# Four products of the first stage taken in turn, their operands loaded in quarters

## The chip, the cores and the metric

The kernel runs on all 8 cores of one Trainium2 chip. Each core computes 256 of the 2048 positions of a sequence. The metric is the device time of the slowest core, in microseconds (us). A profiled execution shows the span of every core, from its first to its last instruction; the time of that execution is a little longer than the slowest core's span.

## The reference, cut to what matters

One layer of a streaming encoder: an RMS norm, one combined projection, windowed attention beside a grouped state-space mixer (S5), a gated merge, and a gated convolutional feed-forward. All data is float32. The part around the change is the projection of the S5 input `u`, which each core computes for its own positions and for those of the other cores too:

```python
h = rms_norm(x, norm_mix[l])
z = h @ w_in[l]
q, k, v, u, g = jnp.split(z, splits, axis=-1)
branch_b = s5_mixer(u, lam_re[l], lam_im[l], log_dt[l], ssm_b_re[l], ssm_b_im[l],
                    ssm_c_re[l], ssm_c_im[l], ssm_d[l], w_glu[l], b_glu[l]) @ w_ssm_branch[l]
```

## The kernel before, in words

**How products are made.** Each float32 operand is split in a high part (rounded to the matmul's type) and a low part (what is left), and a product is the sum of three matmuls: high by high (L663), low by high (L664), high by low (L665). ScalarE makes the high part by a copy (L913, a helper that all its activations share), VectorE (L1367) or GpSimd (L610) the low part by a subtraction.

**The first stage.** Fourteen "pre" products (tiles of 128 positions from elsewhere in the sequence, `PRE = 14`) multiply a unit of `x`, transposed (128 x 1024, 512 KB, eight inner blocks of 128), by the eight inner blocks of `wu` (the `u` columns of the projection, 2 MB), in 24 matmuls 512 columns wide. The order is written out by hand: pre 0 to pre 6, then the four "u" products (the core's own positions, `xr_hi` and `xr_lo` by `wu`, 24 matmuls of 260 columns each), then a small product on `rel_in`, pre 7, some small products of the S5 preparation, pre 8, and so on; then keys, queries, values, gates, and the rest of the layer, all by one list of products (`PLAN`, line 49 on).

**Buffers.** Units go through five slots: the raw unit and its low part share one place. Unit `u` may be loaded when TensorE has marked the last use of unit `u - 5`. Products go to four PSUM banks in turn: pre 4 takes the bank of pre 0, and the first "u" product (the eighth in the list) takes the bank of pre 3, which is free when ScalarE has copied that product out (`pre_out`, to `u_tokens`).

**SyncE's queue (L520 to L560)** issues all loads in one order, and each load's transfer runs on the same queue: unit 0, the four quarters of `wu`, `lam`, units 1 to 3, then stage tiles (rows of `x`, 512 KB each, whose squares give the norm) between the units. A load that must wait for a slot holds back all that is behind it. `tiles` (L543) says which stage tiles follow which unit: unit 3: 0 and 1; unit 4: 2 and 3; unit 5: 4 and 5; unit 6: `xe` (the core's own positions, 1.5 MB), then 6; unit 7: 7 and 8.

**ScalarE's order around the change (L1100 on).** After `wu` it makes the high parts of units 1 to 3 and sums squares of stage tiles 0 to 2. Then it follows the list of products. At the fourth entry, pre 3, it first makes the high part of unit 6 (`high(ahead)`), then waits for `xe` and makes `xr_hi`, squares tile 6 (`pre_squares(7)`), takes the root for tiles 3 to 6 (`pre_root(1)`, which waits for VectorE's variance), and then copies pre 3 out.

**VectorE's order.** Low parts of `wu` and of units 1 to 4, small S5 arithmetic between them, low part of unit 5, more S5 arithmetic, low part of unit 6, `xr_lo` (L1426), four steps of a table of powers (L514 to L518), then the variance of tiles 3 to 6 (L1336) and, after ScalarE's root, their reciprocal norm (L1330).

```python
            for u in range(1, UNITS):
                load_unit(u)
                for t in tiles.get(u, ()):
                    if t == OWN_AT - 1:
                        sp.dma_start(xe[:, :, :], A["xe"]).then_inc(xe_in, 16)
                    load_stage(t)
```

Of the kernel before, what the change touches and what calls it, by code (L numbers as in the profile page):

```python
# [16 lines left out]
F32 = mybir.dt.float32  # L17
F32R = mybir.dt.float32r
# [36 lines left out]

UNIT = 8 * P
SLOTS = 5
DVE_UNIT = 1
RAW = 3
WARM_UP = 14  # L60
LOOK = 3
U_AFTER = HALFPRE - 1
STAGES, RING0, RING = 10, 4, 3
# [52 lines left out]
DVE_FROM = PRE + W_GATE - W_K + 1  # L116
DVE_EARLY = HALFPRE + 2
DVE_MID = range(PRE - 1, PRE + 4)
DVE_UNITS = set(range(DVE_UNIT, DVE_EARLY + 1)) | set(DVE_MID) | set(range(DVE_FROM, UNITS))
NUMBER = {(kind, n): g for g, (kind, n, _) in enumerate(PLAN)}  # L120


def product_parts():

    parts = []
    for g, (kind, n, uses) in enumerate(PLAN):
        if (kind, n) == ("out", 0):
            parts += [(g + j, range(4 * h, 4 * h + 4)) for h in range(2) for j in range(2)]
        elif (kind, n) != ("out", 1):
            parts.append((g, range(len(uses))))  # L130
    return parts

# [115 lines left out]
def build(nc, A):  # L248
    with ExitStack() as ctx:
# [20 lines left out]
        def sem(name):  # L270
            return ctx.enter_context(nc.semaphore(name))


        slot_hi, slot_lo = [], []
        for i in range(SLOTS):
            slot_hi += row(8 * K * i, 8 * K * i + 4 * K, (f"unit_hi{i}", [8, P], F32R))
            slot_lo += row(8 * K * i + 4 * K, 8 * K * i + 8 * K, (f"unit_lo{i}", [8, P], F32R))
        slot_raw = [at(f"unit_raw{i}", 8 * K * i + 4 * K, [8, P]) for i in range(SLOTS)]
        R_BB = 8 * K * SLOTS
        R_XE = R_BB + 4 * K  # L280
        R_WU = R_XE + 12 * K
# [118 lines left out]
        xe_in, gain_in, ident_in, lam_in, bc_in, rel_in, params_in = (  # L400
            sem(f"{n}_loaded") for n in ("x", "gain", "ident", "lam", "b_and_c", "rel", "params"))
        stage_in = [sem(f"stage_loaded{i}") for i in range(STAGES + RING)]
        first_half, first_ready = sem("second_unit_first_half_hi"), sem("second_unit_first_half_ready")
        pool_set = sem("pool_constants_ready")
        neg_ready, mask_ready = sem("neg_ident_ready"), sem("group_mask_ready")
        diag_ready = sem("r_diagonal_ready")
# [114 lines left out]
        def _(sp):  # L521
# [13 lines left out]
                    sp.wait_ge(pre_sq, 1 + t - RING)  # L535
                sp.dma_start(stage[stage_of(t)][:, :], A["xn"][t]).then_inc(stage_in[stage_of(t)], 16)

            load_unit(0)
            for i in range(4):
                load_wu(i)  # L540
            sp.dma_start(lam[:, :, :], A["lam"]).then_inc(lam_in, 16)

            tiles = {3: (0, 1), 4: (2, 3), 5: (4, 5), 6: (6,), 7: (7, 8), 8: (9,), 11: (10, 11, 12), 12: (13, 14), 13: (15, 16)}  # L543
            for u in range(1, UNITS):
                load_unit(u)
                for t in tiles.get(u, ()):
                    if t == OWN_AT - 1:
                        sp.dma_start(xe[:, :, :], A["xe"]).then_inc(xe_in, 16)
                    load_stage(t)
                if u == SLOTS:  # L550
                    sp.dma_start(ident[:, :], A["eye"]).then_inc(ident_in, 16)
                if u == SLOTS + 2:
                    sp.dma_start(bcin[:, :, :, :], A["ssm_bc"]).then_inc(bc_in, 16)
                if u == SLOTS + 3:
                    sp.dma_start(relin[0:32, :], A["rel"]).then_inc(rel_in, 16)
                if u == SLOTS + 5:
                    sp.dma_start(params[:, :], A["params"]).then_inc(params_in, 16)
                if U4_UNIT <= u < U4_UNIT + 2:

                    if u == U4_UNIT:  # L560
                        sp.wait_ge(u_ready, 1)
                        sp.wait_ge(nat_st, 16)
                        sp.wait_ge(xn_ready, KD // 2)
                    dst = u4[:, :, :].rearrange("p (k j) n -> p j k n", j=4)
                    for j in range(2 * (u - U4_UNIT), 2 * (u - U4_UNIT) + 2):
                        for t in range(STEP):
                            sp.dma_start(dst[PC * t:PC * t + PC, j], uS[PC * j:PC * j + PC, :, t, :]).then_inc(u4_in, 16)
                if BIAS_UNIT <= u < BIAS_UNIT + 2:


                    hp = u - BIAS_UNIT
                    heads = A["bias_scr"].rearrange("(g h) q r -> h g (q r)", h=2)
                    src = heads[hp][:, CH - 1:CH - 1 + CH * (NREL - 1)].rearrange("g (q r) -> q g r", q=CH)
                    rows = slice(CH * hp, CH * hp + CH)
                    for s in range(2):
                        sp.dma_start(bias[rows, s, :, :], src[:, :, 0:2 * CH]).then_inc(bias_in, 16)
                if u == END_UNIT:
                    sp.wait_ge(h2n_ready, KD)
                    sp.dma_start(gend[:, :], A["norm_end"]).then_inc(end_in, 16)
                if Y_UNIT <= u < Y_UNIT + 4:  # L580

                    j = u - Y_UNIT
                    wait_side_out(sp, ("y", j))
                    src = y4[:, :, :].rearrange("p (k j) n -> p j k n", j=4)[:, j]
                    for t in range(STEP):
                        sp.dma_start(yT[PC * j:PC * j + PC, :, t, :], src[PC * t:PC * t + PC]).then_inc(y_in, 16)
                if Y_UNIT + 4 <= u < Y_UNIT + 8:

                    k = slice(2 * (u - Y_UNIT - 4), 2 * (u - Y_UNIT - 4) + 2)
                    sp.dma_start(x2[:, k, :], A["xe"][:, k, LEAD:]).then_inc(res_in, 16)  # L590
# [68 lines left out]
        def _(pe):  # L659
# [189 lines left out]
            for g, part in PARTS:  # L849
# [8 lines left out]
                                    xr_hi[:, k, :], xr_lo[:, k, :], k == 0, k == KD - 1)  # L858
                for i in part:
                    u, tile = uses[i]  # L860
                    if u == DVE_UNIT and i == 0:
                        pe.wait_ge(first_ready, 1)
                    elif u > seen and (u != DVE_UNIT or i == KD // 2):
                        unit_wait(pe, unit_ready, u)
                        seen = u
                    hi, lo = slot_hi[u % SLOTS], slot_lo[u % SLOTS]
                    first, last = i == 0, i == len(uses) - 1
                    if kind == "pre":
                        pe.wait_ge(wu_ready, i + 1)
                        ins = three(ps[:, b, :], hi[:, tile, :], lo[:, tile, :], wu_hi[:, i, :], wu_lo[:, i, :], first, last)  # L870
                    else:
                        rh, rl = operand(kind, n, i)
                        ins = three(ps[:, b, 0:WIDTH.get(kind, M)], hi[:, tile, :], lo[:, tile, :], rh, rl, first, last)
                    if (g, i) in MARK_AT:
                        ins.then_inc(marks, 1)
# [33 lines left out]
        def _(act):  # L909
# [3 lines left out]
                return nc.scalar.activation(out, in_, func, **kw)  # L913

            act.dma_start(gain[:, :], A["norm_mix"]).then_inc(gain_in, 16)
            made = [0]

            def high(last):

                while made[0] <= min(last, UNITS - 1):  # L920
                    u = made[0]
                    b = u % SLOTS
                    act.wait_ge(unit_in[b], 16 * (u // SLOTS + 1))
                    first = KD // 2 if u == DVE_UNIT else 0
                    if first:
                        copy(slot_hi[b][:, :first, :], slot_raw[b][:, :first, :]).then_inc(first_half, 1)
                    copy(slot_hi[b][:, first:, :], slot_raw[b][:, first:, :]).then_inc(unit_half[b], 1)
                    made[0] += 1


            high(0)
            act.wait_ge(gain_in, 16)
            for k in range(KD):
                if k % 2 == 0:
                    act.wait_ge(wu_in[k // 2], 16)
                copy(wu_hi[:, k, :], wu_raw[:, k, :], scale=gain[:, k:k + 1]).then_inc(wu_half, 1)
            high(1)
            squared = [0]

            def pre_squares(end):  # L940
# [156 lines left out]
                act.wait_ge(f_made, c + 1)  # L1097
                copy(f_hi[:, c, :], zc[c % 4][0][:, :]).then_inc(f_half, 1)

            high(3)  # L1100
            pre_squares(R_GROUPS[0][1] - 1)
            high(4)
            pre_squares(R_GROUPS[0][1])
# [1 line left out]
            for g, (kind, n, uses) in enumerate(PLAN):  # L1105
# [5 lines left out]
                if kind == "u":  # L1111
# [2 lines left out]
                    wait_product(act, g)  # L1114
                    copy(uT[:, n, :, :].rearrange("p t n -> p n t"), ps[:, b, 0:M].rearrange("p (n t) -> p n t", t=STEP)).then_inc(free, 1)
                elif kind == "pre":
                    if n == 3:
                        act.wait_ge(xe_in, 16)
                        copy(xr_hi[:, :, :], xe[:, :, LEAD:]).then_inc(xr_half, 1)
                    if n < len(SQUARED):  # L1120
                        pre_squares(SQUARED[n])
                    if n == 2:
                        high(ahead)
                        act.wait_ge(angle_ready, 1)
# [165 lines left out]
        def _(dve):  # L1290
# [87 lines left out]
                return PLAN[NUMBER[(kind, n)]][2][0][0]  # L1378


            dve.wait_ge(gain_in, 16)
            for k in range(KD):
                dve.wait_ge(wu_half, k + 1)
                stt(wu_lo[:, k, :], wu_raw[:, k, :], gain[:, k:k + 1], f(wu_hi[:, k, :]), ALU.mult, ALU.subtract).then_inc(wu_ready, 1)  # L1384


            h = slice(0, KD // 2)
            dve.wait_ge(first_half, 1)
            tt(slot_lo[DVE_UNIT][:, h, :], slot_raw[DVE_UNIT][:, h, :], f(slot_hi[DVE_UNIT][:, h, :]), ALU.subtract).then_inc(first_ready, 1)
            unit_low(DVE_UNIT, KD // 2)  # L1390


            unit_low(2)
            dve.wait_ge(lam_in, 16)
            exp_of(s["dt"], s["ldt"])
            unit_low(3)
            unit_low(4)
            pre_norm(0)
            link(tt(s["lrdt"], s["lamr"], s["dt"], ALU.mult))
# [568 lines left out]
```

## Time and profile before

| | us |
|---|---|
| median of 3 runs (lowest to highest) | 477.72 (477.56 to 477.84) |
| the profiled execution, its own time | 477.33 |
| its slowest core's span (core 1) | 475.5 |
| spans of the eight cores | 473.5 to 475.5 |

The profile shows, per core, when each engine ran what, and what ended each idle stretch. "Line" is the line of the kernel, PE is TensorE, ACT ScalarE, DVE VectorE, POOL GpSimd, SP SyncE. Rows of a timeline give start, duration, engine, line, operation, output and inputs, count, and in brackets the idle time before it and what ended that. Rows of a table by stretch give the stretch, its length, the busy time and count of each engine, the granted TensorE clock (1.00 is 2.4 GHz, 0.50 is 1.2 GHz), the mean busy share of the 16 DMA engines and the rate in GB/s.

### The profile page before, as it was taken

The page shows a single profiled execution, that of the slowest core. Times are in us where ns is not written, and L with a number is a line of the kernel's source. Part 1 is how long each engine was busy: PE and PEld are TensorE (multiplying, and loading weights), DVE is VectorE, ACT ScalarE, POOL GpSimd, SP SyncE. Part 2 cuts the span into 40 slices and gives each one's busy share as a digit, 9 for nine tenths or more (in the row PEclk, how much of TensorE's full clock was granted, in tenths as well). Part 3 has the DMA queues.
Part 4 walks back from the last instruction along what each step waited for, and adds up shares of the span by engine and source line. Part 5 has one row for each costly group of instructions (what it writes and reads, how often), then busy time and mean ns, then how long its engine had stood idle before and what let it go on. Part 6 is the DMA issues. An engine that isn't in the chain of part 4 may idle for free. (4 is left out here: it accounts for less than half of the span.)

```text
span 475.5 us, 8481 instructions; the slowest of 8 cores (473.5 to 475.5 us)
## 1 busy us (share of the span) xinstructions
PE 462.8 (97%) x3317; PEld 430.0 (90%) x3317; DVE 371.5 (78%) x652; ACT 296.2 (62%) x511; POOL 39.7 (8%) x59
## 2 busy tenths in 40 slices
PE   5999999999999999999999999999999999999994
PEld 5888988878999999899999999999999999888883
DVE  1668989799998899982789889998888887644432
ACT  4685837776236856887766867776666666444333
POOL 2000000892172000000000000000000000000000
PEclk9899999999999999999999999999999999999999
DMA  7999448413562254433864645556555556455432
GB/s 208 319 329 326 164 138 206 134 48 102 122 173 95 91 179 160 141 104 89 247 228 149 207 170 184 181 170 230 178 178 182 187 189 194 143 200 192 151 113 88
DMA packets 30767, 81.86 MB, mean 172 GB/s; under 512 B 9032, under 2 KB 11880, under 8 KB 30600
## 3 DMA queue, kind: packets, MB, share of 16 engines
q1 hardware_dynamic: 28288, 80.21, 52.1%
q10 hardware_dynamic: 2440, 1.12, 1.1%
q8 instruction: 26, 0.43, 0.4%
q14 instruction: 13, 0.11, 0.1%
HBM read 78.42 MB, written 1.44 MB: 168 GB/s over the span
## 5 line engine op out<-in xcount | busy, mean ns | idle before, releaser
L1367 DVE TENSOR_TENSOR unit_lo<-unit_raw,unit_hi 128x1024 fp32r<-128x1024 f32 (+1 forms) x113 | 137.1, 1217 | 42.6 <-ACT unit_hi L913 41.6
L913 ACT ACTIVATE unit_hi<-unit_raw 128x1024 fp32r<-128x1024 f32 (+1 forms) x121 | 126.8, 1049 | 47.8 <-DMA unit_raw<-in_wu 39.9
L663 PE MATMUL ps<-h2n_hi,unit_hi 128*128 128x258 f32 x304 | 86.0, 283 | 0.5 <-DVE zcv L1795 0.5
L665 PE MATMUL ps<-h2n_hi,unit_lo 128*128 128x258 f32 x304 | 85.9, 283 | 0.0
L664 PE MATMUL ps<-h2n_lo,unit_hi 128*128 128x258 f32 x304 | 85.3, 281 | 0.0
L663 PE MATMUL ps<-h_hi,unit_hi 128*128 128x260 f32 (+2 forms) x224 | 65.6, 293 | 0.0
L665 PE MATMUL ps<-h_hi,unit_lo 128*128 128x260 f32 (+2 forms) x224 | 64.1, 286 | 0.0
L664 PE MATMUL ps<-h_lo,unit_hi 128*128 128x260 f32 (+2 forms) x224 | 63.9, 285 | 0.0
L663 PEld LDWEIGHTS ps<-h2n_hi,unit_hi 128*128 128x128 f32 x304 | 57.2, 188 | 0.7 <-DVE zcv L1795 0.7
L664 PEld LDWEIGHTS ps<-h2n_lo,unit_hi 128*128 128x128 f32 x304 | 57.3, 189 | 0.0
L665 PEld LDWEIGHTS ps<-h2n_hi,unit_lo 128*128 128x128 f32 x304 | 57.0, 188 | 0.0
L663 PE MATMUL ps<-wu_hi,unit_hi 128*128 128x512 f32 x112 | 45.7, 408 | 4.5 <-DVE wu_lo L1384 3.8
L664 PE MATMUL ps<-wu_lo,unit_hi 128*128 128x512 f32 x112 | 44.6, 399 | 0.0
L665 PE MATMUL ps<-wu_hi,unit_lo 128*128 128x512 f32 x112 | 44.6, 399 | 0.0
L663 PEld LDWEIGHTS ps<-h_hi,unit_hi 128*128 128x128 f32 x224 | 42.1, 188 | 0.8 <-issue 0.4
L664 PEld LDWEIGHTS ps<-h_lo,unit_hi 128*128 128x128 f32 x224 | 42.2, 188 | 0.1
L665 PEld LDWEIGHTS ps<-h_hi,unit_lo 128*128 128x128 f32 x224 | 42.1, 188 | 0.0
L663 PE MATMUL ps<-unit_hi,f_hi 128*128 128x512 f32 x88 | 35.0, 398 | 0.0
L664 PE MATMUL ps<-unit_lo,f_hi 128*128 128x512 f32 x88 | 34.7, 395 | 0.0
L665 PE MATMUL ps<-unit_hi,f_lo 128*128 128x512 f32 x88 | 34.7, 394 | 0.0
L663 PEld LDWEIGHTS ps<-wu_hi,unit_hi 128*128 128x128 f32 x112 | 21.7, 194 | 9.5 <-POOL unit_lo L610 3.9
L665 PEld LDWEIGHTS ps<-wu_hi,unit_lo 128*128 128x128 f32 x112 | 21.7, 193 | 4.8
(336 smaller groups left out, 956.5 us busy)
## 6 DMA issues: line engine op xcount, KB each, us to landing
unit_raw<-in_wu SPq DMA_DIRECT2D x106, 512.0 KB, 3.4
stage<-in_xn SPq DMA_DIRECT2D x17, 512.0 KB, 12.2
unit_raw<-in_xpt SPq DMA_DIRECT2D x14, 512.0 KB, 10.7
wu_raw<-in_wu SPq DMA_DIRECT2D x4, 512.0 KB, 9.8
x_ext<-in_xe SPq DMA_DIRECT2D x1, 1536.0 KB, 14.4
x<-in_xe SPq DMA_DIRECT2D x4, 260.0 KB, 4.3
u_steps<-u_scaled SPq DMA_DIRECT2D x16, 32.5 KB, 1.9
y<-y_steps SPq DMA_DIRECT2D x16, 32.5 KB, 2.0
```

What stands on the lines that cost most here:

```text
L663: mm(out, lh, rh, start=first, stop=False)
L664: mm(out, lh, rl, start=False, stop=False)
L665: return mm(out, ll, rh, start=False, stop=last)
L913: return nc.scalar.activation(out, in_, func, **kw)
L1367: tt(slot_lo[b][:, c, :], slot_raw[b][:, c, :], f(slot_hi[b][:, c, :]), ALU.subtract).then_inc(unit_ready[b], 1)
```

## The change

Pre 0 to pre 3 are multiplied in turn, two inner blocks at a time: blocks 0 and 1 of all four products, then blocks 2 and 3 of all four, and so on. Their four units are loaded, and split in high and low, in quarters of two blocks, between the quarters of `wu`; the first quarter of `wu` is loaded as two single blocks. The low part of unit 0 moves from GpSimd to VectorE. The warm-up ahead of the first product has 18 matmuls in place of 14. Stage tiles 4 and 5 are loaded ahead of unit 5, tile 6 and `xe` ahead of unit 6. At pre 3 ScalarE squares tile 6 ahead of its wait for `xe`. The address arithmetic of the slots, which the quarters need as one table, is left out here.

```diff
-DVE_UNIT = 1
+QUAD, WORDS = 4, 2 * P
-WARM_UP = 14
+WARM_UP = 18
-DVE_UNITS = set(range(DVE_UNIT, DVE_EARLY + 1)) | set(DVE_MID) | set(range(DVE_FROM, UNITS))
+DVE_UNITS = set(range(DVE_EARLY + 1)) | set(DVE_MID) | set(range(DVE_FROM, UNITS))
...
-        elif (kind, n) != ("out", 1):
+        elif (kind, n) == ("pre", 0):
+            parts += [(g + j, range(2 * q, 2 * q + 2)) for q in range(4) for j in range(QUAD)]
+        elif (kind, n) != ("out", 1) and (kind != "pre" or n >= QUAD):
             parts.append((g, range(len(uses))))
...
-            load_unit(0)
-            for i in range(4):
-                load_wu(i)
+            def load_quarter(units, q, signal):
+                src = A["xpt"][units, :, q * WORDS:(q + 1) * WORDS].rearrange("u p (k n) -> p u k n", n=P)
+                sp.dma_start(quarter(unit_raw, 1, units, q), src).then_inc(signal, 16)
+
+            load_quarter(slice(0, 1), 0, quarter_in[0])
+            sp.dma_start(wu_raw[:, 0, :], A["wu"][W_U][:, 0:SW]).then_inc(wu_first, 16)
+            sp.dma_start(wu_raw[:, 1, :], A["wu"][W_U][:, SW:]).then_inc(wu_in[0], 16)
+            load_quarter(slice(1, QUAD), 0, quarter_in[1])
+            for q in range(1, 3):
+                load_wu(q)
+                load_quarter(slice(0, QUAD), q, quarter_in[q + 1])
+            load_wu(3)
+            for u in range(QUAD):
+                load_quarter(slice(u, u + 1), 3, unit_in[u])
             sp.dma_start(lam[:, :, :], A["lam"]).then_inc(lam_in, 16)
 
-            tiles = {3: (0, 1), 4: (2, 3), 5: (4, 5), 6: (6,), 7: (7, 8), 8: (9,), 11: (10, 11, 12), 12: (13, 14), 13: (15, 16)}
-            for u in range(1, UNITS):
+            tiles = {4: (2, 3, 4, 5), 5: (6,), 6: (7,), 7: (8,), 8: (9,), 11: (10, 11, 12), 12: (13, 14), 13: (15, 16)}
+            load_stage(0)
+            load_stage(1)
+            for u in range(QUAD, UNITS):
                 load_unit(u)
                 for t in tiles.get(u, ()):
+                    load_stage(t)
                     if t == OWN_AT - 1:
                         sp.dma_start(xe[:, :, :], A["xe"]).then_inc(xe_in, 16)
-                    load_stage(t)
...
-                    if u == DVE_UNIT and i == 0:
-                        pe.wait_ge(first_ready, 1)
-                    elif u > seen and (u != DVE_UNIT or i == KD // 2):
+                    if u < QUAD:
+                        if i in (0, 2, 4):
+                            pe.wait_ge(quarter_ready, 1 + (u > 0) if i == 0 else 2 + i // 2)
+                        elif i == 6:
+                            unit_wait(pe, unit_ready, u)
+                    elif u > seen:
...
-            made = [0]
+            made = [QUAD]
...
-            high(0)
+            quarter_high(slice(0, 1), 0, quarter_in[0]).then_inc(quarter_half, 1)
             act.wait_ge(gain_in, 16)
             for k in range(KD):
-                if k % 2 == 0:
+                if k == 0:
+                    act.wait_ge(wu_first, 16)
+                elif k % 2 == 0 or k == 1:
                     act.wait_ge(wu_in[k // 2], 16)
                 copy(wu_hi[:, k, :], wu_raw[:, k, :], scale=gain[:, k:k + 1]).then_inc(wu_half, 1)
-            high(1)
+                if k in (1, 3, 5):
+                    quarter_high(slice(k == 1, QUAD), k // 2, quarter_in[k // 2 + 1]).then_inc(quarter_half, 1)
+            for u in range(QUAD):
+                quarter_high(slice(u, u + 1), 3, unit_in[u]).then_inc(unit_half[u], 1)
...
-            high(3)
             pre_squares(R_GROUPS[0][1] - 1)
...
+                    if n < len(SQUARED):
+                        pre_squares(SQUARED[n])
                     if n == 3:
                         act.wait_ge(xe_in, 16)
                         copy(xr_hi[:, :, :], xe[:, :, LEAD:]).then_inc(xr_half, 1)
-                    if n < len(SQUARED):
-                        pre_squares(SQUARED[n])
...
+            def quarter_low(units, q):
+
+                return tt(quarter(unit_lo, 1, units, q), quarter(unit_raw, 1, units, q), f(quarter(unit_hi, 0, units, q)), ALU.subtract)
+
+            dve.wait_ge(quarter_half, 1)
+            quarter_low(slice(0, 1), 0).then_inc(quarter_ready, 1)
             dve.wait_ge(gain_in, 16)
             for k in range(KD):
                 dve.wait_ge(wu_half, k + 1)
                 stt(wu_lo[:, k, :], wu_raw[:, k, :], gain[:, k:k + 1], f(wu_hi[:, k, :]), ALU.mult, ALU.subtract).then_inc(wu_ready, 1)
-            h = slice(0, KD // 2)
-            dve.wait_ge(first_half, 1)
-            tt(slot_lo[DVE_UNIT][:, h, :], slot_raw[DVE_UNIT][:, h, :], f(slot_hi[DVE_UNIT][:, h, :]), ALU.subtract).then_inc(first_ready, 1)
-            unit_low(DVE_UNIT, KD // 2)
-            unit_low(2)
+                if k in (1, 3, 5):
+                    dve.wait_ge(quarter_half, 2 + k // 2)
+                    quarter_low(slice(k == 1, QUAD), k // 2).then_inc(quarter_ready, 1)
+            for u in range(QUAD):
+                unit_wait(dve, unit_half, u)
+                quarter_low(slice(u, u + 1), 3).then_inc(unit_ready[u], 1)
             dve.wait_ge(lam_in, 16)
             exp_of(s["dt"], s["ldt"])
-            unit_low(3)
             unit_low(4)
```

## Rows read from the trace of the kernel before

**Rows 1.** The page: busy time of each engine, its share of the span.

```profile
PE 462.8 (97%) x3317; PEld 430.0 (90%) x3317; DVE 371.5 (78%) x652; ACT 296.2 (62%) x511; POOL 39.7 (8%) x59
```

**Rows 2.** The cores: span and mean granted TensorE clock.

```profile
core 0: 473.5 us, clock 0.998
core 1: 475.5 us, clock 0.991
...
core 3: 474.7 us, clock 0.993
core 4: 474.8 us, clock 0.993
```

**Rows 3.** TensorE's timeline on core 1: warm-up, first product, first "u" matmul.

```profile
1.03 5.86 PE L846 MATMUL ps<-ones 128*128 128x128 f32 x28 [1.03 <-POOL ones L602]
10.64 0.76 PE L663 MATMUL ps<-wu_hi,unit_hi 128*128 128x512 f32 x1 [3.75 <-DVE wu_lo L1384]
...
51.56 0.28 PE L663 MATMUL ps<-xr_hi,wu_hi 128*128 128x260 f32 x1
```

**Rows 4.** The first "u" matmul in TensorE's timeline on core 3, then core 4.

```profile
50.67 0.39 PE L663 MATMUL ps<-xr_hi,wu_hi 128*128 128x260 f32 x1 [0.39 <-ACT u_tokens L913]
...
50.45 0.28 PE L663 MATMUL ps<-xr_hi,wu_hi 128*128 128x260 f32 x1
```

**Rows 5.** ScalarE's timeline on core 1, around its entry for pre 3.

```profile
37.01 1.05 ACT L913 ACTIVATE unit_hi<-unit_raw 128x1024 fp32r<-128x1024 f32 x1
39.34 1.96 ACT L913 ACTIVATE xr_hi<-x_ext 128x2080 fp32r<-128x2080 f32 x1 [1.28 <-DMA x_ext<-in_xe]
41.20 1.05 ACT L913 ACTIVATE stage<-stage 128x1024 f32<-128x1024 f32 x1
...
47.90 0.21 ACT L913 ACTIVATE pre_std<-pre_var 128x4 f32<-128x4 f32 x1 [4.26 <-DVE pre_var L1336]
49.21 0.69 ACT L913 ACTIVATE u_tokens<-ps,r_pre 128x512 f32<-128x512 f32 x1 [1.10 <-DVE r_pre L1330]
```

**Rows 6.** VectorE's timeline on core 1, the same stretch.

```profile
40.06 1.22 DVE L1367 TENSOR_TENSOR unit_lo<-unit_raw,unit_hi 128x1024 fp32r<-128x1024 f32 x1
41.33 2.33 DVE L1426 TENSOR_TENSOR xr_lo<-x_ext,xr_hi 128x2080 fp32r<-128x2080 f32 x1
...
47.69 0.17 DVE L1336 TENSOR_SCALAR pre_var<-ssq_pre 128x4 f32<-128x4 f32 x1
```

**Rows 7.** SyncE's timeline, stage tile 6 issued: on core 1, then core 4.

```profile
25.61 0.67 SPq L536 DMA_DIRECT2D stage<-in_xn  x1
...
24.36 0.65 SPq L536 DMA_DIRECT2D stage<-in_xn  x1
```

**Rows 8.** DMA view, that issue: KB, us to landing; core 1, core 4.

```profile
stage<-in_xn SPq DMA_DIRECT2D x1, 512.0 KB, 15.5
...
stage<-in_xn SPq DMA_DIRECT2D x1, 512.0 KB, 17.1
```

**Rows 9.** Table by stretch on core 1.

```profile
2.00:5.00 3.00, 3.00 (x16) 3.00 (x15) 0.00 (x0) 0.47 (x1) 0.00 (x0) 1.00 0.67 192
40.00:45.00 5.00, 5.00 (x24) 4.14 (x23) 4.79 (x12) 3.62 (x4) 0.00 (x0) 1.00 1.00 329
236.00:238.00 2.00, 2.00 (x19) 2.00 (x18) 1.96 (x4) 1.33 (x5) 0.00 (x0) 1.00 0.78 190
```

**Rows 10.** The page's DMA issues: count, KB each, median us from issue to landing.

```profile
wu_raw<-in_wu SPq DMA_DIRECT2D x4, 512.0 KB, 9.8
...
x<-in_xe SPq DMA_DIRECT2D x4, 260.0 KB, 4.3
```

**Rows 11.** TensorE's timeline on core 0: the first product.

```profile
9.45 0.47 PE L663 MATMUL ps<-wu_hi,unit_hi 128*128 128x512 f32 x1 [3.45 <-DVE wu_lo L1384]
```

**Rows 12.** Table by stretch, the first products: core 1, then core 4.

```profile
10.60:16.60 6.00, 5.96 (x14) 4.72 (x15) 4.71 (x7) 4.30 (x7) 0.00 (x0) 0.51 1.00 314
...
10.60:16.60 6.00, 5.95 (x19) 4.77 (x20) 5.12 (x8) 4.56 (x8) 0.00 (x0) 0.72 0.98 302
```

More of the change, by code:

```diff
@@ L271, in sem, with quarter @@
             return ctx.enter_context(nc.semaphore(name))
[L274 to L278, printed above, removed]
+        unit_hi, unit_lo, unit_raw = (at(name, 0, [SLOTS, 2, 8, P], dt) for name, dt in (("unit_hi", F32R), ("unit_lo", F32R), ("unit_raw", F32)))
+        slot_hi, slot_lo, slot_raw = ([t[:, i, part] for i in range(SLOTS)] for t, part in ((unit_hi, 0), (unit_lo, 1), (unit_raw, 1)))
+        def quarter(table, part, units, q):
+            return table[:, units, part, 2 * q:2 * q + 2, :]
         R_BB = 8 * K * SLOTS
@@ L402, in build @@
         stage_in = [sem(f"stage_loaded{i}") for i in range(STAGES + RING)]
-        first_half, first_ready = sem("second_unit_first_half_hi"), sem("second_unit_first_half_ready")
+        quarter_in, quarter_half, quarter_ready = [sem(f"quarter_loaded{i}") for i in range(4)], sem("quarter_hi"), sem("quarter_ready")
+        wu_first = sem("wu_first_loaded")
         pool_set = sem("pool_constants_ready")
@@ L923, in high, with quarter_high @@
                     act.wait_ge(unit_in[b], 16 * (u // SLOTS + 1))
[L924 to L927, printed above, removed]
+                    copy(slot_hi[b][:, :, :], slot_raw[b][:, :, :]).then_inc(unit_half[b], 1)
                     made[0] += 1
-            high(0)
+            def quarter_high(units, q, loaded):
+                act.wait_ge(loaded, 16)
+                return copy(quarter(unit_hi, 0, units, q), quarter(unit_raw, 1, units, q))
+            quarter_high(slice(0, 1), 0, quarter_in[0]).then_inc(quarter_half, 1)
             act.wait_ge(gain_in, 16)
             for k in range(KD):
-                if k % 2 == 0:
+                if k == 0:
+                    act.wait_ge(wu_first, 16)
+                elif k % 2 == 0 or k == 1:
                     act.wait_ge(wu_in[k // 2], 16)
                 copy(wu_hi[:, k, :], wu_raw[:, k, :], scale=gain[:, k:k + 1]).then_inc(wu_half, 1)
-            high(1)
+                if k in (1, 3, 5):
+                    quarter_high(slice(k == 1, QUAD), k // 2, quarter_in[k // 2 + 1]).then_inc(quarter_half, 1)
+            for u in range(QUAD):
+                quarter_high(slice(u, u + 1), 3, unit_in[u]).then_inc(unit_half[u], 1)
             squared = [0]
```

## The prediction, made before the change was run

> **What bounds the kernel now.** I read the page first: TensorE is busy for 97% of the span [rows 1], so time can be gained only where it waits, or where it runs at the lower clock. The cores come next: core 1 is the slowest, with 475.5 us, and cores 1, 3 and 4 show a mean clock of 0.991 to 0.993, core 0 one of 0.998 [rows 2]. TensorE's timeline on core 1 says where this comes from [rows 3]: the warm-up ends at 6.89 us, the first product starts at 10.64 after 3.75 us of idling, and the first products run at half the clock (0.51 over 6.0 us [rows 12]). That is what the change is aimed at: the 3.75 us, and the (1 - 0.51) x 6.0 = 2.9 us that the lower clock takes.
>
> The next thing to see is how much of an earlier start would last. The first "u" matmul starts at 51.56 us on core 1 [rows 3], 50.67 on core 3 and 50.45 on core 4 [rows 4]. Taken from the spans [rows 2] this leaves 423.9, 424.0 and 424.35 us. So behind that matmul every core takes about 424 us, whatever went before, and **the time is the latest start of "u" plus 424**. On core 3 that start already waits, for ScalarE's copy of pre 3 out of its bank [rows 4]. The chain behind it, on core 1: `xr_hi` starts at 39.34, when `xe` has landed; `xr_lo` starts at 41.33; the variance comes at 47.69, after `xr_lo` and the powers; the copy of pre 3 runs from 49.21 to 49.90 [rows 5, 6]. So "u" can't start sooner than 49.90 - 39.34 = 10.6 us after `xr_hi` starts. On core 1 TensorE came 1.6 us later than that; this 1.6 is all that an earlier start can bring there.
>
> **The change, part by part.**
>
> *The earlier start.* First products: 384 KB must be there, not 1024 KB. The warm-up gets 4 more matmuls, 8 more records; 5.86 / 28 = 0.209 us each [rows 3], so it ends near 1.03 + 36 x 0.209 = 8.6 us, and the product follows with hardly a gap. From 10.64 to 51.56 core 1 ran 168 matmuls, 2.9 us of it lost to the clock, so one takes 38.0 / 168 = 0.226 us. The four products take 96 x 0.226 = 21.7 us. An estimated 1 to 1.5 us of waits for quarters comes on top, so pre 4 starts near 31.5 (before: 51.56 - 72 x 0.226 = 35.3). TensorE leads by nearly 4 us there.
>
> *The split on ScalarE and VectorE.* The same columns in more pieces, plus the low part of unit 0, which GpSimd made. The last quarters land where unit 3 landed before (4096 against 4120 KB into the queue), and what follows on both engines waits for tile 0 and unit 4, which keep their places. I cost this at nothing: TensorE's later wait for "u" hides it; without that cover the 1.5 us above would count.
>
> *The order of the loads* decides. Units 0 to 3 are freed later: unit 0 with pre 0's last quarter, near 27.5 us. Behind unit 5's wait in SyncE's queue now stand tile 6, `xe`, the identity and unit 6. Counted in KB from the start, the old queue had unit 6 end at 8792, `xe` at 10328, tile 6 at 10840. The new one has tile 5 at 7704, unit 5 at 8216, tile 6 at 8728, `xe` at 10264 and **unit 6 at 10840**: 4096 of quarters and `wu`, 24 `lam`, 3584 tiles, 1536 units 4 to 6, 1536 `xe`, 64 identity. So unit 6 lands where tile 6 landed before, as the stream is full (share 1.00, 329 GB/s [rows 9]) and moves the same bytes. That is 25.61 + 15.5 = 41.1 us on core 1 and 24.36 + 17.1 = 41.5 on core 4 [rows 7, 8]; in the old kernel its high part was made at 37.01 [rows 5].
>
> *What waits for it.* At pre 3 ScalarE makes the high part of unit 6 first. Queued behind that are the square of tile 6, now ahead of `xe`, then `xr_hi`, the root, and the copy of pre 3. With 1.05 us each for the high part and the square [rows 5], `xr_hi` starts 2.1 us after unit 6 has landed, and "u" 10.6 us later: at 41.1 + 12.7 = 53.8 on core 1, 41.5 + 12.7 = **54.2 on core 4**. Then core 4 ends at 54.2 + 424.35 = 478.55, where the slowest core took 475.5. TensorE's lead is lost in this wait, and 3.05 us more. Work behind "u" keeps its 424 us: on core 3 VectorE stood to "u" as it will now, and nothing came late.
>
> *What the smaller pieces cost the stream.* 2 MB come in rows of 1 KB, not 4, by five more transfers. The trace of before has no such stream. At the lower end it costs nothing: early on the engines are busy only 0.67 of the time [rows 9], and the rate is shared with other cores. At the upper end I take the stretch with the 260 KB loads [rows 9, 10], whose rows of 260 columns are 1040 bytes: 190 / 0.78 = 244 GB/s, so 2.1 MB take 8.6 us in place of 6.4, which is +2.2. That stretch held mixed transfers and gaps, so I stay near the lower end: +0.4, a short hole before unit 5's load included. SyncE's five more issues of 0.67 us [rows 7] lie under transfers that land 15 us after their issue [rows 8].
>
> [...]
>
> *The clock.* Pre 6 can start when unit 6's low part is made, 1.05 + 1.22 + an estimated 0.2 us after landing [rows 5, 6], and takes 24 x 0.226 = 5.4; it ends 7.9 us after the landing, "u" starts at 12.7: TensorE idles for 4.8 us. Before, 3.75 us of idling brought the clock down on core 1, 3.45 on core 0 did not [rows 2, 3, 11]. So I expect half the clock in the "u" products. Cost: 2.9 us by core 1, (1 - 0.72) x 6.0 = 1.7 by core 4 [rows 12], nothing if it holds. I take 1.7.
>
> **The sum.** 478.55 + 0.4 + 1.7 = 480.65 for the slowest span. The profiled execution took 477.33 for a span of 475.5, so 1.83 more: 482.5. The median of the runs shown is 0.39 above that execution: 482.8 us, about 1.1% slower.
>
> **The rivals.**
>
> *No fall of the clock.* All as above, but the "u" products run at 2.4 GHz. For it: 3.45 us of idling left the clock alone. Against: 4.8 is well past 3.75. Time: 482.8 - 1.7 = 481.1. Chance 0.18.
>
> *Unit 6 is there in time*, which is the other side. It is decided at ScalarE's entry for pre 3: if unit 6 lands by 39.34 - 2.1 = 37.2 us on core 1, `xe` ends the wait as before. For it: unit 6 is issued near 29 us, and transfers overlap in flight [rows 10]. Against: tile 6 landed at 41.1, behind `xe` at 39.3, though issued within a microsecond of it; transfers land in their order. The floor is then core 3, which already waited for this chain: 474.7 + 1.83 + 0.39 = 476.9, or 0.17% less; TensorE's lead beyond that goes into the wait. Chance 0.12, of which 0.05 gain over 0.2%.
>
> *The small pieces slow the stream* by the upper bound, 2.2 in place of 0.4: 484.6. For it: the five more transfers. Against: the bounds above. Chance 0.08. [...]
>
> *The first product does not come earlier* (the quarters arrive no sooner, the clock falls all the same). That changes nothing in the time as long as pre 6 ends before 53.8; it is no case of its own.
>
> **How the numbers follow.** The forecast has 0.62. A measurement of this kernel tells about 0.2%, 1 us, from no change. Slower by more: 0.62 + 0.18 + 0.08 = 0.88; within: 0.07; faster: 0.05. The low end is the case without a fall of the clock and without a cost of the pieces, 480.7, less 0.8 for landings that differ between runs: 479.9. The high end is 2.9 for the clock, 484.0, and most of the slow stream: 485.2. Left out are the 0.12 of unit 6 in time and a little above.
>
> **What would show each step.** In the profile after: the first product near 8 to 9 us with almost no idle time before it; unit 6's high part waiting for its load until 41 to 42; `xr_hi` two operations behind it, near 43.5; the variance near 51.5; the first "u" matmul at 53 to 55, released by the copy of pre 3 after about 5 us of idling; a granted clock near 0.5 just after; and 424 us from there to the end but for what the clock takes. Wrong would be: unit 6 landed before 38, "u" started before 51, or another stage than this one that changed its length.

## The result, and the profile after

The changed kernel took 485.06, 485.98 and 488.58 us, a median of 485.98, against 477.64 of the kernel before on the same chip. The ratio on record is **1.0182, 95% interval 1.0157 to 1.0207**, so 1.8% slower. A fourth run of 539.6 us, in which the cores of one die showed a granted clock near 0.81, is left out, and so are such runs in all medians and ratios here. The prediction said 482.8, with a range up to 485.2: slower was right, the size was too small. The profiled execution is the one of 485.98, with a slowest span of 484.1.

The cores of the changed kernel [rows 2 for before]:

```profile
core 1: 484.1 us, clock 0.988
...
core 4: 483.9 us, clock 0.988
core 5: 479.4 us, clock 0.994
```

Every core is longer than before, but by very different amounts: core 1 by 8.6 us, core 5 by 4.8 (from 474.6). What differs between them has to be found.

TensorE's timeline on core 1, warm-up to the first "u" matmul (with [rows 3]):

```profile
1.03 6.29 PE L864 MATMUL ps<-ones 128*128 128x128 f32 x36 [1.03 <-POOL ones L620]
7.08 0.47 PE L681 MATMUL ps<-wu_hi,unit_hi 128*128 128x512 f32 x1
...
9.93 0.50 PE L681 MATMUL ps<-wu_hi,unit_hi 128*128 128x512 f32 x1 [1.91 <-DVE wu_lo L1417]
...
11.27 0.50 PE L681 MATMUL ps<-wu_hi,unit_hi 128*128 128x512 f32 x1 [0.38 <-DVE unit_lo L1410]
...
47.44 0.47 PE L681 MATMUL ps<-wu_hi,unit_hi 128*128 128x512 f32 x1 [2.97 <-issue]
...
57.60 0.58 PE L681 MATMUL ps<-xr_hi,wu_hi 128*128 128x260 f32 x1 [4.48 <-ACT u_tokens L934]
```

The first product starts at 7.08 in place of 10.64, almost without idling. After that TensorE waits 1.91 + 0.38 us for quarters, 2.97 before pre 6, and 4.48 before "u", which starts 6.0 us later than before. The last wait ends with ScalarE's copy of pre 3. The chain to that copy, in ScalarE's and then VectorE's timeline on core 1 (with [rows 5, 6]):

```profile
45.02 1.06 ACT L934 ACTIVATE unit_hi<-unit_raw 128x1024 fp32r<-128x1024 f32 x1 [7.25 <-DMA unit_raw<-in_xpt]
45.98 1.04 ACT L934 ACTIVATE stage<-stage 128x1024 f32<-128x1024 f32 x1
...
47.02 1.93 ACT L934 ACTIVATE xr_hi<-x_ext 128x2080 fp32r<-128x2080 f32 x1
...
55.55 0.21 ACT L934 ACTIVATE pre_std<-pre_var 128x4 f32<-128x4 f32 x1 [5.29 <-DVE pre_var L1363]
56.86 0.69 ACT L934 ACTIVATE u_tokens<-ps,r_pre 128x512 f32<-128x512 f32 x1 [1.11 <-DVE r_pre L1357]
```

```profile
46.11 1.23 DVE L1394 TENSOR_TENSOR unit_lo<-unit_raw,unit_hi 128x1024 fp32r<-128x1024 f32 x1 [5.54 <-ACT unit_hi L934]
48.98 2.33 DVE L1458 TENSOR_TENSOR xr_lo<-x_ext,xr_hi 128x2080 fp32r<-128x2080 f32 x1 [1.65 <-ACT xr_hi L934]
...
55.34 0.17 DVE L1363 TENSOR_SCALAR pre_var<-ssq_pre 128x4 f32<-128x4 f32 x1
```

ScalarE stands idle for 7.25 us until unit 6 has landed, then come the high part, the square of tile 6, `xr_hi` at 47.02, and "u" 10.6 us behind it. That is the chain that the prediction described, and on all eight cores "u" starts 12.5 to 12.7 us after unit 6 has landed. The landing that starts the chain is off: 45.0 on core 1, where 41.5 was expected. Why it is late stands in SyncE's timeline on core 1 and in the DMA view of the same core from 0 to 40 us, GB/s in each us:

```profile
29.54 0.33 SPq L534 DMA_DIRECT2D unit_raw<-in_xpt  x1
29.91 0.43 SPq L541 DMA_DIRECT2D stage<-in_xn  x1
30.38 0.43 SPq L567 DMA_DIRECT2D x_ext<-in_xe  x1
30.86 1.42 SPq L569 DMA_DIRECT2D ident<-in_eye  x1
32.32 0.60 SPq L534 DMA_DIRECT2D unit_raw<-in_xpt  x1
```

```profile
GB/s 0 30 54 324 6 121 229 353 374 275 356 380 263 322 302 302 280 275 359 351 328 291 344 336 303 328 344 303 270 94 12 49 283 303 193 258 291 283 344 233
```

The stream that the prediction took as full **ran dry**: 94, 12 and 49 GB/s from 29 to 32 us. Unit 5 (the row at 29.54) waits for the end of pre 0; everything that could be loaded without it was in by then, and everything else is queued behind it. Unit 6, the row at 32.32, needs 12.7 us more to land. Core 5 had no such hole; its DMA view and its unit 5:

```profile
GB/s 0 15 209 190 0 141 272 415 250 332 325 359 232 294 332 359 228 341 253 299 315 348 266 373 348 356 344 311 315 344 340 365 430 356 389 252 290 227 284 324
```

```profile
27.51 0.33 SPq L534 DMA_DIRECT2D unit_raw<-in_xpt  x1
```

There unit 5 was issued 2 us sooner, the rate stays above 300 through the stretch, and unit 6 landed at 41.3. Over the eight cores it goes together: unit 5 issued at 27.1 to 27.5, unit 6 landed at 40.9 to 41.4 (cores 2, 5, 7); issued at 27.8 to 28.8, landed at 42.5 to 44.2 (cores 0, 3, 6); issued at 29.5 and 29.7, landed at 45.0 and 44.9 (cores 1, 4). Inside the middle group the order is not kept: core 0 issued unit 5 last, at 28.8, and has the earliest landing of the three, 42.5; its stream fell to 180 GB/s there, not to nothing.

Behind "u" the table by stretch on core 1 shows the clock:

```profile
56.00:58.00 2.00, 0.40 (x2) 0.40 (x3) 1.86 (x6) 1.14 (x2) 0.00 (x0) 0.62 0.75 287
58.00:60.00 2.00, 2.00 (x11) 2.00 (x11) 1.97 (x4) 2.00 (x4) 0.00 (x0) 0.50 0.09 35
60.00:62.00 2.00, 2.00 (x11) 2.00 (x11) 2.00 (x3) 2.00 (x5) 0.00 (x0) 0.50 0.00 0
62.00:64.00 2.00, 2.00 (x14) 2.00 (x13) 1.93 (x4) 2.00 (x4) 0.00 (x0) 0.68 0.00 0
```

The granted clock is at 0.50, that is 1.2 GHz, until some way past 62. From "u" to the end core 1 took 484.1 - 57.6 = 426.5 us, where it took 423.9 before.

### The profile page after: what moved, and what is told of

Its sections match the earlier page's. It is cut to its first block and busy times, and to the rows that moved or that the text cites. A ratio compares the mean times of both kernels' runs of the same rounds, so it can differ in the third digit from the quotient of the medians.

```text
span 484.1 us, 8519 instructions; the slowest of 8 cores (478.9 to 484.1 us)
## 1 busy us (share of the span) xinstructions
PE 465.5 (96%) x3325; PEld 431.7 (89%) x3325; DVE 371.5 (77%) x656; ACT 297.2 (61%) x514; POOL 37.3 (8%) x58
## 5 line engine op out<-in xcount | busy, mean ns | idle before, releaser
L1394 DVE TENSOR_TENSOR unit_lo<-unit_raw,unit_hi 128x1024 fp32r<-128x1024 f32 x110 | 134.1, 1222 | 55.7 <-ACT unit_hi L934 54.5
L682 PE MATMUL ps<-wu_lo,unit_hi 128*128 128x512 f32 x112 | 44.3, 396 | 0.0
L683 PE MATMUL ps<-wu_hi,unit_lo 128*128 128x512 f32 x112 | 44.2, 395 | 0.0
## 6 DMA issues: line engine op xcount, KB each, us to landing
x_ext<-in_xe SPq DMA_DIRECT2D x1, 1536.0 KB, 12.5
```

What stands on the lines that cost most here:

```text
L682: mm(out, lh, rl, start=False, stop=False)
L683: return mm(out, ll, rh, start=False, stop=last)
L1394: tt(slot_lo[b][:, c, :], slot_raw[b][:, c, :], f(slot_hi[b][:, c, :]), ALU.subtract).then_inc(unit_ready[b], 1)
```

## The experiments

Theory: the whole loss comes from the late landing of unit 6 (its new place in the stream, and the hole), from what is queued behind it, and from the clock that falls meanwhile. Rivals: the small pieces slow the stream; or the early products themselves cost something. Every ratio is to the kernel before on the same chip. No kernel leaves out work.

**Fill the hole.** Tile 6 is loaded ahead of unit 5, `xe` after it:

```diff
-            tiles = {4: (2, 3, 4, 5), 5: (6,), 6: (7,), 7: (8,), ...
+            tiles = {4: (2, 3, 4, 5, 6), 6: (7,), 7: (8,), ...
```

> The changed kernel with one edit: stage tile 6 is loaded ahead of unit 5, so that 512 KB more stand in the queue before the load that waits for pre 0's last quarter; unit 6 keeps its place at 10840 KB. Theory A (the stream runs dry while unit 5's load waits): the stretch of 28 to 32 us no longer shows a DMA share near 0 on any core, unit 6 lands 1 to 2 us sooner on the cores that had the hole (near 43 in place of 45), the first u matmul stays 12.6 us behind that landing, and the time falls by 1.5 to 3 us, to about 484 to 485.5. Theory B (the small pieces slow the stream): unit 6 still lands at 44 to 45 on the slowest cores and the time stays at 486 to 488.

Ratio 1.0117 (1.0073 to 1.0162), from two runs of 483.48 and 484.17 us. Unit 6 landed at 39.3 to 42.5 on cores 0 to 5, and "u" again came 12.6 later. On core 1 it landed at 39.3 where it had been 45.0; the hole is not gone everywhere, as core 0, with 42.5, still had 131 GB/s from 30 to 32 us and core 3 180. The latest landing comes 2.5 us earlier, with an edit that touches no quarter. With only two runs behind this ratio, the next two experiments are the sharper ones.

**The order of the loads alone**, in the kernel before, with whole units. Unit 5 waits for pre 0, which there ends near 16 us:

```diff
-            tiles = {3: (0, 1), 4: (2, 3), 5: (4, 5), 6: (6,), 7: (7, 8), ...
+            tiles = {3: (0, 1), 4: (2, 3, 4, 5), 5: (6,), 6: (7,), 7: (8,), ...
```

(and `xe` behind tile 6, and the square of tile 6 ahead of the wait for `xe`, as in the change)

> The kernel before, its units loaded and multiplied whole, with the changed order alone: tiles 4 and 5 ahead of unit 5, tile 6 and xe ahead of unit 6, and tile 6 squared ahead of the wait for xe. Unit 5 still waits for pre 0 alone, which ends near 16 us. By the theory of the prediction unit 6 lands where tile 6 landed, at 40.2 to 41.5, u starts 12.6 later at 52.8 to 54.1, TensorE idles 2 to 4 us before it, and the time is 479.5 to 482 us (1.003 to 1.009). If the order alone costs what the whole change cost (1.8%), the hole in the stream has no part in it: 487.

**The same order, unit 5 issued late.** The only further edit:

```diff
-                    sp.wait_ge(marks, MARK_UNIT[u - SLOTS])
+                    sp.wait_ge(marks, MARK_UNIT[2 if u == SLOTS else u - SLOTS])
```

> As the run with the changed order alone, but unit 5 is issued only when pre 2 has ended (27.6 to 30 us), about when it is issued in the changed kernel (27.1 to 29.7); no load is in small pieces. If the hole in the stream is what the prediction missed: the stream runs dry at 28 to 32 us, unit 6 lands at 43 to 45, 2 to 3.5 us later than in the run with the order alone, u starts at 55.5 to 57.6, and the time is 484 to 487 us (1.013 to 1.020). If the small pieces were it: as the run with the order alone, within 1 us.

The order alone: 480.02 us, ratio 1.0056 (1.0034 to 1.0079); unit 6 landed at 39.3 to 41.0. With unit 5 late: 485.5 us, ratio **1.0166 (1.0148 to 1.0184)**, the change's own ratio within the intervals, in a kernel without a single quarter and without an early start. Unit 6 landed at 38.4 to 45.6, in the main by the time of unit 5's issue: 26.9 us gave 38.4, 27.8 gave 40.1, 28.8 gave 43.1, 29.3 gave 45.6, though 30.5 gave 44.9. Both times came out as expected; the landings spread wider than said, downward on the cores that happened to issue unit 5 early and up to 45.6 on core 0. The "u" row and the table by stretch of its slowest core, core 0, beside the table of core 4 with the order alone:

```profile
58.24 0.39 PE L663 MATMUL ps<-xr_hi,wu_hi 128*128 128x260 f32 x1 [2.85 <-ACT u_tokens L913]
```

```profile
28.00:30.00 2.00, 2.00 (x11) 1.65 (x10) 1.53 (x10) 0.90 (x3) 0.00 (x0) 1.00 0.22 88
30.00:32.00 2.00, 2.00 (x10) 1.67 (x9) 1.69 (x11) 2.00 (x4) 0.00 (x0) 1.00 0.28 51
```

```profile
28.00:30.00 2.00, 2.00 (x10) 1.67 (x9) 1.39 (x9) 0.90 (x3) 0.00 (x0) 1.00 1.00 340
30.00:32.00 2.00, 2.00 (x10) 1.66 (x9) 1.69 (x11) 2.00 (x5) 0.00 (x0) 1.00 1.09 360
```

The columns to read are the last two, DMA share and GB/s: 88 and 51 against 340 and 360.

**The small pieces alone**, in the kernel before: units 1 to 4 each loaded in four quarters, at their old places.

```diff
+            def load_pieces(u):
+                for q in range(4):
+                    src = A["xpt"][u][:, q * 2 * P:(q + 1) * 2 * P].rearrange("p (k n) -> p k n", n=P)
+                    sp.dma_start(slot_raw[u][:, 2 * q:2 * q + 2, :], src).then_inc(unit_in[u] if q == 3 else piece_in[u], 16)
...
-                load_unit(u)
+                (load_pieces if 1 <= u < SLOTS else load_unit)(u)
```

> The kernel before, with units 1 to 4 each loaded in four quarters (16 transfers with rows of 1 KB, in place of 4 with rows of 4 KB; 12 issues more, where the change has five more), in the old order. If small pieces cost little: tile 6 lands at 40.2 to 42 (40.2 to 41.5 in the kernel before), unit 5 less than 0.5 us later than its 27.8 to 29.9, and the time is that of the kernel before within 0.2%. If they cost the 2.2 us of the prediction's upper bound: tile 6 lands at 42.4 to 43.7, u starts 1.5 to 2 us later, and the time is 0.3 to 0.5% longer.

477.25 us, ratio 0.9996 (0.9986 to 1.0007). Tile 6 landed at 40.3 to 41.8, on the mean 41.0 against 40.8 before. Twelve transfers more cost nothing that can be measured; the rival falls.

**The clock.** Nine more warm-up matmuls (18 records) between pre 6 and "u", into a bank that nothing uses then:

```diff
+                if PLAN[g][:2] == ("u", 0):
+                    for _ in range(FILL):
+                        mm(ps[:, 7, 0:P], ones[:, :], ones[:, :], start=True, stop=True)
```

> The changed kernel with nine more warm-up matmuls (18 records of 128 columns, about 3.5 us) between pre 6 and the first u product, in the stretch in which TensorE idles; they compute nothing that is used. Theory A (the idling of 4.4 us brings the clock down for the u products): u starts at the same time after unit 6's landing, the granted clock stays at 1.00 in the 10 us behind it, and the stretch from u to the end falls from 425.5 to 427.1 us to 424 to 424.5; time 1.5 to 2.9 us less, about 484.5 to 486. If the clock is not the cause of the 2 us, nothing changes: 486 to 488.

Ratio 1.0131 (1.0103 to 1.0159). The idle time before "u" fell to between 2.1 and 2.5 us; from 54 to 64 us the granted clock stayed at 1.00 on five cores and was 0.83, 0.86 and 0.91 on three (0, 2, 5). Core 0, then core 1:

```profile
54.00:64.00 10.00, 10.00 (x73) 10.00 (x72) 9.90 (x10) 8.23 (x14) 0.00 (x0) 0.83 0.05 19
```

```profile
54.00:64.00 10.00, 7.54 (x64) 7.35 (x63) 9.38 (x20) 7.67 (x13) 0.00 (x0) 1.00 0.28 107
```

From "u" to the end the five took 423.9 to 424.5 us, the three 425.5 to 426.2. So the excess over 424 behind "u" goes with the clock: where the clock held, at most 0.5 us is left.

**What is queued behind unit 6.** First unit 6 ahead of tile 6 and `xe` (`tiles`: `6: (6, 7)`):

> The changed kernel with one edit: stage tile 6 and the core's own positions are loaded behind unit 6, not ahead of it. Theory A (u starts 12.6 us after unit 6 lands, of which 2.1 are its high part and the square of tile 6, and 10.6 the chain from xr_hi): unit 6 lands at 37 to 40, ScalarE now waits for the own positions, which land where unit 6 did (41 to 45), and u starts 10.6 us after that, 2 us sooner than before; TensorE idles longer ahead of u (near 8 us); the time falls by about 2 us, to 485. Theory C (TensorE's late pre 6 is what counts): pre 6 starts 3 us sooner on the slowest cores and the time falls by 3 us or more.

Ratio 1.0101 (1.006 to 1.0141). Unit 6 landed at 33.2 to 37.8, but `xe`, now behind the hole and last, at 38.7 to 44.3; "u" came 10.6 behind that, at 49.3 to 55.0, and TensorE idled 2.5 to 5.0 us before it (near 8 had been expected). The wait for unit 6 has become a wait for `xe`. Then the other way: the root and the copy of pre 3 no longer wait behind unit 6, `xr_lo` and the powers (on ScalarE and on VectorE):

```diff
                     if n == 3:
+                        pre_root(1)
+                        pre_out(n)
+                        high(ahead)
                         act.wait_ge(xe_in, 16)
...
+            pre_norm(1)
             unit_low(6)
...
-                if step[0] == P // 8:
-                    pre_norm(1)
```

> The changed kernel with one edit in the order of VectorE and ScalarE: the variance and root of tiles 3 to 6 and the copy of pre 3 come ahead of unit 6's high part and of the powers. The loads stay as they are. Theory A (the chain behind unit 6 holds u): u starts as soon as pre 6 has ended and xr_lo is made, 8 us after unit 6's landing in place of 12.6; the idling of 4.4 us ahead of u and the lower clock behind it are gone; the stretch behind u takes 424 to 426 us (the table of powers may now be late by 1 to 2); time 479 to 481, 6 to 8 us less than the changed kernel. Theory D (something else in the first 55 us holds u): u moves by less than 2 us, time 484 or more.

480.18 us, ratio 1.0048 (1.0032 to 1.0064), with the hole still there: unit 6 landed at 39.3 to 44.8. TensorE doesn't idle before "u" now, and the clock from 54 to 64 us is 1.00 on all cores. The wait before pre 6 stays: 1.5 to 2.7 us, where it was 0.9 to 3.3 in the changed kernel. So the order of one root on two engines was worth 1.3% of the 1.8%.

**Can the early start pay?** Three steps. `best`: the moved root, tile 6 ahead of unit 5, unit 6 ahead of `xe`:

> The changed kernel with the hoisted root, tile 6 loaded ahead of unit 5, and unit 6 ahead of xe. If the changed kernel lost its time to the late landing of unit 6 and to what was queued behind it, and to nothing else: unit 6 lands at 34 to 37 us, xe at 39 to 42, TensorE idles neither before pre 6 (2.0 to 2.7 us in the run with the hoisted root alone) nor before u, u starts where pre 6 ends, at 47 to 51, the rest is 424 us, and the time is 476 to 478 us (0.995 to 1.000 of the kernel before). If something that the early start can't pass is next (VectorE's powers, which start behind xr_lo and so behind xe: in the run with the hoisted root three cores idled 1.2 us behind u for them), the gain is less than the idle time removed: 478 to 479.

479.33 us, ratio 1.0038 (1.0025 to 1.0052): no gain. Unit 6 landed at 35.3 to 37.6, about as expected, but four cores still idled 1.7 to 2.6 us before pre 6, and three 0.7 to 1.2. ScalarE on core 0 says why:

```profile
38.61 1.28 ACT L934 ACT_TABLE_LOAD   x1
40.71 0.21 ACT L934 ACTIVATE pre_std<-pre_var 128x4 f32<-128x4 f32 x1 [0.81 <-DVE pre_var L1364]
42.02 0.69 ACT L934 ACTIVATE u_tokens<-ps,r_pre 128x512 f32<-128x512 f32 x1 [1.11 <-DVE r_pre L1358]
42.61 1.05 ACT L934 ACTIVATE unit_hi<-unit_raw 128x1024 fp32r<-128x1024 f32 x1
```

The high part of unit 6, there since 35.7, stands at 42.61 behind the root, which I had moved ahead of it. `best2` puts the high part first, `xr_hi` ahead of the copy, and on VectorE the variance and unit 6's low part ahead of the second phase product, one power step ahead of `xr_lo`:

> As the run with the hoisted root and both loads moved, but ScalarE makes unit 6's high part ahead of the root of tiles 3 to 6, xr_hi ahead of the copy of pre 3, and VectorE makes unit 6's low part and the variance ahead of the second phase product, and the first power step ahead of xr_lo. In that run unit 6 had landed at 35 to 38 us, but its high part stood behind the root until 42.6 on core 0, and TensorE waited 2.6 us before pre 6 with a granted clock of 0.57 behind it. If the order on these two engines was all that was left: no idle before pre 6 over 0.5 us, u at 48.4 to 50.3, a rest of 424 to 424.8, a time of 475.5 to 477 us (0.995 to 0.998 of the kernel before). If the early start is worth nothing (TensorE loses at the quarters what it gains, clock included): u at 49.5 to 51.5 as in the kernel before, and a time within 0.2% of it, 477 to 479.

478.17 us, ratio 1.0001 (0.9989 to 1.0013). The idle time before pre 6 is gone and "u" starts at 48.1 to 51.5, but two other waits remain. On core 1 the quarters cost 2.12 + 1.14 us of idling and a granted clock of 0.59 from 10 to 16 us; on cores with an early "u" TensorE waits for VectorE's powers, on core 6:

```profile
68.72 1.94 PE L731 MATMUL ps<-ident,powers 128*128 128x128 f32 x16 [1.23 <-DVEq L1481]
```

`best3` takes away both, with `WARM_UP = 30`, and with the powers handed on, and the own norm made, ahead of the copies and the tile-power product:

> As the run with ScalarE's and VectorE's order mended, with two further changes: 30 warm-up matmuls in place of 18, so that the first product starts near 9.5 us and meets its quarters with less waiting (in that run cores 0, 1 and 3 waited 2.2 to 3.2 us for quarters and ran at a granted clock of 0.50 for 4 to 6 us behind it); and VectorE hands on the powers, and makes the norm of the own tiles, ahead of two copies and the tile-power product (TensorE waited up to 1.7 us there in that run, on cores whose u started before 50 us). If these two waits are what ate the early start: idle between first product and u under 1 us in all, a clock of 1.00 from 10 to 20 us on all cores, u at 48 to 50, a rest of 424 us, and a time of 475.5 to 477 us (0.995 to 0.998 of the kernel before). If the quarters' landing itself sets TensorE's time, more warm-up only moves the idle: u at 49.5 to 51 and no change against the kernel before.

477.5 us, ratio 0.9993 (0.9976 to 1.0011). The first product starts at 9.65 to 10.55 and then meets its quarters (only core 3 waits, 1.36 us), and the clock from 10 to 16 us is 1.00 on all cores; the row of core 1:

```profile
10.00:16.00 6.00, 6.00 (x28) 4.58 (x27) 3.63 (x5) 3.50 (x6) 0.00 (x0) 1.00 1.03 306
```

"u" starts at 48.2 to 50.25, and the wait for the powers is gone. TensorE then waits 0.2 to 1.5 us near 88 us, for VectorE again, which has yet to empty a bank there, and core 5, the slowest with 475.9 us, waited 1.40 us before pre 5, as its unit 5 landed at 36.8. The row near 88 us on core 5:

```profile
90.30 2.01 PE L738 MATMUL ps<-u_tokens,power_table 128*128 128x112 f32 x16 [1.37 <-DVEq L1529]
```

From "u" to the end the cores took 424.3 to 425.7 us, where 424 had been expected. The wait near 88 us ends 45.8 to 46.8 us after `xr_hi` starts on every core, and on core 5 VectorE idles for only 0.8 us from 44 to 91. So VectorE's own work, which starts when `xe` has landed, comes next. In this order `xr_hi` starts at 40.9 to 44.0, where it started at 38.0 to 40.1 in the kernel before. No run moved `xe` forward again. With nearly every wait that the change brought removed, the kernel is as fast as before, not faster. The mended order of ScalarE and VectorE was not tried in the kernel before, so what the early start alone gives or costs stays open.

## Why the prediction was right and where it was wrong

- **"The time is the latest start of u plus 424" held** on all cores of all runs where the clock held and no later wait came in. "u" = landing of unit 6 + 12.6 held, within 0.3 us, in the runs where that landing set the start of "u".
- **The step that failed is "+0.4, a short hole before unit 5's load included".** Unit 6 landed at 45.0 and 44.9 on the slowest cores, where 41.5 and 41.9 follow from the prediction: 3.0 to 3.5 us too little for the hole. The count of KB was right where there was no hole: 41.3 on core 5, 39.3 to 41.0 in the run with the order alone. `late5` shows that the late issue of unit 5, with the hole that it leaves, brings the missing time by itself.
- **Behind it stands an earlier step**: pre 0's last quarter "near 27.5", with "an estimated 1 to 1.5 us of waits for quarters", of which the prediction says that "TensorE's later wait for "u" hides it". On core 1 the first product came sooner than predicted (7.08, not 8.6, as the 36 warm-up records took 0.175 us each and not 0.209), but the waits were 2.3 us, and the granted clock fell to 0.72 from 10 to 16 us, which takes (1 - 0.72) x 6.0 = 1.7 (the table's rows stand below). On core 5 the waits were 1.6, at a clock of 1.00. Against core 5 that makes core 1 0.7 + 1.7 - 0.3 (its earlier first product) = 2.1 us later, and its unit 5 was issued 2.0 us later. All eight cores agree: the three with 0.72 from 10 to 16 us (0, 1, 4) issued unit 5 at 28.8 to 29.75, the five with 1.00 at 27.1 to 28.3. The prediction's sum had no fall of the clock in this stretch. TensorE's delay was not hidden, since a load waited for it. Core 5's 27.5 agrees with the prediction partly by luck: its first product came 1.2 us sooner than said (7.37), and the stretch behind it took as much longer. Pre 4 started near 47.44 - 2.97 - 48 x 0.226 = 33.6, not 31.5.
  The stretch on core 1, then core 5 of the changed kernel:

```profile
10.00:16.00 6.00, 5.62 (x17) 4.16 (x18) 5.01 (x6) 4.44 (x7) 0.00 (x0) 0.72 1.01 321
```

```profile
10.00:16.00 6.00, 5.48 (x25) 4.26 (x24) 4.57 (x6) 3.99 (x6) 0.00 (x0) 1.00 1.02 317
```

- **The clock**: it fell as predicted. 1.7 was taken; core 1 lost 426.5 - 423.9 = 2.6, core 4 426.4 - 424.35 = 2.05. The rival without a fall (0.18) didn't come about on any core.
- **The pieces**: costing them at nearly nothing was right: twelve more transfers gave a ratio of 0.9996. The Trainium skill, "DMA: Bandwidth & Descriptors", section "Anatomy of one DMA", gives a fixed cost of about 2.0 us to each transfer on GpSimd's path. These loads go by SyncE's queue; twelve such costs paid in turn would be an estimated 24 us, and tile 6 landed 0.15 us later.
- **The sum**: against 480.65 for the slowest span, 484.1 came: 3.0 by a start of "u" at 57.6 in place of 54.2 + 0.4, and 0.45 net for the rest (core 1, not 4, was last). The profiled execution added 1.88 to its span, as predicted (1.83).
- **"this 1.6 is all that an earlier start can bring there"** was not put to the test. It rests on the 10.6 us from the start of `xr_hi` to "u", and the mended order cuts these to 5.8 to 7.4 in `best3`. There the latest "u" starts 1.3 us sooner than before (50.25 against 51.56), the wait near 88 us takes it back, and nothing measurable is gained.

## What to carry to other kernels

A load that waits for a buffer is released by the engine that frees the buffer: any edit that makes that engine finish with it later moves the load, and with it all that is queued behind it. Work out, for each core, whether the bytes queued ahead last until then, and put loads that wait for nothing ahead of the one that waits. When products are interleaved, all their buffers come free late and together, so look at the first load into one of them before looking at the first matmul.

## What the runs showed of the hardware

An emptied stream doesn't restart at once, and not always equally fast. On core 1 of the changed kernel unit 5 was issued at 29.54, and the DMA view from 29 to 33 us, GB/s in each 0.1 us, shows no byte from 30.4 to 31.7:

```profile
GB/s 123 246 205 41 123 41 41 82 41 0 41 0 41 41 0 0 0 0 0 0 0 0 0 0 0 0 0 123 328 41 123 410 164 123 287 410 287 246 410 369
```

So 2.2 us lay between the issue and the first data. Read in the same way, it was 2.3 us on core 4, and in the run with unit 5 issued late 1.9 to 2.5 us on cores 0, 2, 4 and 7 but 0.9 to 1.0 on cores 1, 3 and 6. What makes the difference stays open. Behind the hole the stream was slower too, 259 and 288 GB/s on core 1 in the stretches from 32 to 40 us against 320 before it; whether the other cores took that share was not tried.

The clock didn't go by the length of an idle time alone. Around the start of "u" in the changed kernel it fell on all eight cores, after 4.4 to 4.5 us of idling on seven of them and after 2.80 on core 6:

```profile
56.80 0.39 PE L681 MATMUL ps<-xr_hi,wu_hi 128*128 128x260 f32 x1 [2.80 <-ACT u_tokens L934]
```

Core 6 was also at 0.50 from 48 to 50 us, behind 3.28 us of idling before pre 6, while core 1, with 2.97 us there, stayed at 1.00. On core 5 the clock was back at 1.00 by 58 us, 4 us after its "u" began, on core 1 by 64, 6 us after. In the run with warm-up matmuls, 2.43 us of idling on core 0 came with a fall and 2.46 on core 1 with none; in the kernel before, 3.45 on core 0 came with none [rows 11], its clock being 1.00 from 8 to 16 us.
